# Cosine and sine loaded by tile, three projection slots asked for later, and a staging ring of three

### What is the reference?

```python
def _project(x, pos, norm1_g, w_in):
    h = _rmsnorm(x, norm1_g)
    z = h @ w_in
    qa = _rope(z[..., :o1].reshape(B, S, N_KV_A, GROUP_A, HEAD_DIM), pos)
    ka = _rope(z[..., o1:o2].reshape(B, S, N_KV_A, HEAD_DIM), pos)
    va = z[..., o2:o3].reshape(B, S, N_KV_A, HEAD_DIM)
    ...                                   # the same for three dilated groups qb, kb, vb
    return qa, ka, va, qb, kb, vb, jax.nn.sigmoid(z[..., o6:o7]), jax.nn.sigmoid(z[..., o7:])

def _prompt_layer(x, ...):
    qa, ka, va, qb, kb, vb, gate_a, gate_b = _project(x, pos, norm1_g, w_in)
    oa, _ = _banded_attention(qa, ka, va, sinks)
    state_a = jnp.stack([ka[:, S - rows_a:], va[:, S - rows_a:]], axis=2)
    for gi, (win, dil) in enumerate(DILATED_PAIRS):        # (128, 1), (512, 4), (2048, 16)
        ...                                                # attention over tokens d apart
        states_b.append(jnp.stack([kb[:, S - rows:, gi], vb[:, S - rows:, gi]], axis=2))
    ob = _merge_dilated(outs, lses, x.dtype)
    m = gate_a * (oa @ w_pa) + gate_b * (ob @ w_pb)
    x = x + m @ w_o
    gu = _rmsnorm(x, norm2_g) @ w_gu
    return x + (jax.nn.silu(gu[..., :D_FF]) * gu[..., D_FF:]) @ w_down, state_a, states_b
```

### What does the change do?

Three things change. Cosine and sine are loaded in four quarters of 512 columns, each asked for behind the input tiles of its quarter, and VectorE waits for the quarter that it uses. Projection slot one alone is asked for ahead of the first projection; slots two to four are asked for after the transposes of sequence 0. The staging ring has three buffers, and the sample's projections go through it, copied by VectorE instead of ScalarE. ScalarE's scratch row is placed in regions that other tiles use at other times, and the third staging buffer takes its space.

```diff
--- before.py
+++ after.py
@@ -169,7 +169,10 @@
 
-        self.ask(n + 9 - key[2] if key[1] == "a" and key[2] > 6 else n + 3)
+        if n:
+            self.ask(n + 9 - key[2] if key[1] == "a" and key[2] > 6 else n + 3)
+        else:
+            self.ask(0)
         return n
...
@@ -208,7 +211,9 @@
             self.ropes[s, "sz", i] = True
-            self.add("sz", 1.8, bank=self.xbank(), i=i, n=n, ncol=it["ncol"])
+            sg = self.sg
+            self.sg += 1
+            self.add("sz", 1.8, s=s, bank=self.xbank(), i=i, n=n, ncol=it["ncol"], sg=sg)
 
...
@@ -341,12 +346,14 @@
                 self.add("xload", **tiles[i])
-            self.add("trig", s=s)
+            self.add("trig", s=s, t=0)
 
...
                     self.add("xload", **tiles[i + 4])
+                    if (i + 4) % 4 == 3:
+                        self.add("trig", s=s, t=(i + 4) // 4)
 
...
@@ -361,6 +368,7 @@
             turn(16)
+            self.ask(3)
         for f in first:
...
@@ -466,7 +474,8 @@
                     if (s, g, n, part) == (0, 3, 0, 1):
-                        self.add("trig", s=1)
+                        for t in range(4):
+                            self.add("trig", s=1, t=t)
                     for j in range(4):
...
@@ -513,7 +522,7 @@
 A_COLS = (512, 256, 512, 256, 512, 256, 512, 512, 256)
-STORES = (["st%d" % i for i in range(2)] + ["yout%d" % j for j in range(4)] + ["newout", "ysout"]
+STORES = (["st%d" % i for i in range(3)] + ["yout%d" % j for j in range(4)] + ["newout", "ysout"]
           + ["bulk%d" % i for i in range(8)])
...
@@ -577,7 +586,6 @@
         stats = A.alloc(64, F32)
-        junk = A.alloc(1024, BF16)
         S_hT = A.alloc(8 * 16, BF16).rearrange("p (c t) -> p c t", c=8)
...
@@ -607,8 +615,9 @@
         rden = [region(85 + 2 * i, 512, F32) for i in range(2)]
-        stg = [region(89 + 2 * i, 512, F32) for i in range(2)]
+        stg = [region(89 + 2 * i, 512, F32) for i in range(3)]
         x0t = [region(kb, 1024, F32) for kb in (62, 66, 74, 78)]
+        junk0 = region(82, 1024, BF16)
         hn0 = [region(70 + 2 * i, 1024, BF16) for i in range(2)]
...
@@ -619,10 +628,11 @@
         g2b = region(44, 1024, F32)
+        junk = region(48, 1024, BF16)
         aT = region(50, 22 * 512, BF16).rearrange("p (c t) -> p c t", c=22)
...
         gfb = region(88, 1024, F32)
-        e_all = m1 + 93 * KB
+        e_all = m1 + 95 * KB
 
...
@@ -659,6 +669,7 @@
         S_y = A.alloc(1024, F32)
+        S_junk = A.alloc(1024, BF16)
         assert A.off <= e_all, ("sample phase does not fit", A.off, e_all)
...
@@ -673,8 +684,8 @@
                 end_q[it["s"]] = it["q"]
-            elif it["what"] == "ks" or (it["what"] == "v" and it["st"]):
-                end_sg[it["s"], it["sg"] % 2] = it["sg"]
+            elif it["what"] in ("ks", "sz") or (it["what"] == "v" and it["st"]):
+                end_sg[it["s"], it["sg"] % 3] = it["sg"]
         x0_end = max(it["h"] for it in ITEMS if it["what"] == "turn" and it["kind"] == "x0")
...
@@ -783,7 +794,7 @@
                     pe.wait_ge(*E.at("turn_" + s_turn["by"], s_turn["h"]))
-                claim(it["bank"], "sz", i)
+                claim(it["bank"], "stgd", it["sg"])
                 for c8 in range(8):
...
@@ -1088,7 +1099,7 @@
 
-            def norm(x, nid, npart=128):
+            def norm(x, nid, npart=128, junk=junk):
                 c = 4 * (nid % 16)
...
@@ -1100,7 +1111,7 @@
                     act.wait_ge(*E.at("x0_%d" % (i % 4), i))
-                    norm(x0t[i % 4][0:n, :], it["nid"], n)
+                    norm(x0t[i % 4][0:n, :], it["nid"], n, junk0)
                 elif kind == "x1":
...
@@ -1154,13 +1165,6 @@
                          ).then_inc(*E.hit("vcopy", (s, k, i)))
-
-            def sample_z(it):
-                i, n = it["i"], it["ncol"]
-                act.wait_ge(*E.at("szmm", i))
-                if i:
-                    act.wait_ge(*E.at("szo", (i - 1, len(SZ_COLS[i - 1]) - 1)))
-                act.copy(junk.bitcast(F32)[0:NS, 0:n], PB(it["bank"])[0:NS, 0:n]).then_inc(*E.hit("sz", i))
 
...
@@ -1260,7 +1264,7 @@
                 act.wait_ge(*E.at("s_x1", 1))
-                norm(S_xs[0:N, :], PLAN.nid + 1, N)
+                norm(S_xs[0:N, :], PLAN.nid + 1, N, S_junk)
                 turned_s(S_hT, "s_hT", 1)
...
@@ -1272,7 +1276,7 @@
                 act.wait_ge(*E.at("s_dn", 1))
-                norm(S_xs[0:N, :], PLAN.nid + 2, N)
+                norm(S_xs[0:N, :], PLAN.nid + 2, N, S_junk)
 
...
@@ -1292,8 +1296,6 @@
                     v_copy(it)
-                elif what == "sz":
-                    sample_z(it)
                 elif what == "scores":
...
@@ -1355,10 +1357,9 @@
                 r, t = it["r"], it["t"]
-                if ("trig", it["s"]) not in seen:
-                    seen.add(("trig", it["s"]))
-                    dve.wait_ge(*E.at("cos", it["s"]))
-                    dve.wait_ge(*E.at("sin", it["s"]))
+                if ("trig", it["s"], t) not in seen:
+                    seen.add(("trig", it["s"], t))
+                    dve.wait_ge(*E.at("trig%d" % t, (it["s"], "sin")))
                 dve.wait_ge(*E.at("zb", r))
...
@@ -1380,16 +1381,16 @@
 
-            def stage(it, n, kind, key):
+            def stage(it, n, kind, key, npart=128):
                 sg = it["sg"]
                 dve.wait_ge(*E.at(kind, key))
-                if sg >= 2:
-                    dve.wait_ge(*E.at("st%d" % (sg % 2), sg - 2))
+                if sg >= 3:
+                    dve.wait_ge(*E.at("st%d" % (sg % 3), sg - 3))
                 if it["s"] and ("st", it["s"]) not in seen:
...
                         dve.wait_ge(*E.at("yout%d" % j, 3))
-                dve.tensor_copy(stg[sg % 2][:, 0:n], PB(it["bank"])[:, 0:n]).then_inc(*E.hit("stgd", sg))
+                dve.tensor_copy(stg[sg % 3][0:npart, 0:n], PB(it["bank"])[0:npart, 0:n]).then_inc(*E.hit("stgd", sg))
 
...
@@ -1603,6 +1604,8 @@
                     stage(it, 128 * len(it["blocks"]), "kst", it["kq"])
+                elif what == "sz":
+                    stage(it, it["ncol"], "szmm", it["i"], NS)
                 elif what == "v" and it["st"]:
...
@@ -1796,17 +1799,18 @@
 
-            def trig(s):
-                if s:
+            def trig(s, t):
+                if s and t == 0:
                     sp.wait_ge(*E.at("mT", (3, 7)))
                     sp.wait_ge(*E.at("act", (3, 21)))
-                sp.dma_start(out=cosT, in_=c_cos).then_inc(*E.dma("cos", s))
-                sp.dma_start(out=sinT, in_=c_sin).then_inc(*E.dma("sin", s))
+                c = slice(t * 512, (t + 1) * 512)
+                sp.dma_start(out=cosT[:, c], in_=c_cos[:, c]).then_inc(*E.dma("trig%d" % t, (s, "cos")))
+                sp.dma_start(out=sinT[:, c], in_=c_sin[:, c]).then_inc(*E.dma("trig%d" % t, (s, "sin")))
 
...
                 out = state_out(k)[s]
-                src = stg[sg % 2][:, 0:128 * len(blocks)].rearrange("p (j h e) -> p j h e", j=len(blocks), h=2)
+                src = stg[sg % 3][:, 0:128 * len(blocks)].rearrange("p (j h e) -> p j h e", j=len(blocks), h=2)
                 h0 = 0 if k == 6 else 2 * (k % 2)
...
@@ -1816,10 +1820,10 @@
                 if len(blocks) == 1:
-                    sp.dma_start(out=dst, in_=src).then_inc(*E.dma("st%d" % (sg % 2), sg))
+                    sp.dma_start(out=dst, in_=src).then_inc(*E.dma("st%d" % (sg % 3), sg))
                 else:
                     sp.dma_start(out=dst.rearrange("p j h e -> p j (h e)"), in_=src.rearrange("p j h e -> p j (h e)")
-                                 ).then_inc(*E.dma("st%d" % (sg % 2), sg))
+                                 ).then_inc(*E.dma("st%d" % (sg % 3), sg))
 
...
@@ -1827,21 +1831,22 @@
                 if k == 6:
-                    dst, src = out[:, 1, :, :].rearrange("r h e -> r (h e)"), stg[sg % 2][:, 384:512]
+                    dst, src = out[:, 1, :, :].rearrange("r h e -> r (h e)"), stg[sg % 3][:, 384:512]
                 elif d == 1:
-                    dst, src = out[:, 1, :, :].rearrange("r h e -> r (h e)"), stg[sg % 2][:, 256:512]
+                    dst, src = out[:, 1, :, :].rearrange("r h e -> r (h e)"), stg[sg % 3][:, 256:512]
                 else:
...
                     dst = out[:, 1, :, :].rearrange("(i r) h e -> i r (h e)", r=d)[:, r0:r0 + 2, :]
-                    src = stg[sg % 2].rearrange("p (b f) -> p b f", b=2)
-                sp.dma_start(out=dst, in_=src).then_inc(*E.dma("st%d" % (sg % 2), sg))
+                    src = stg[sg % 3].rearrange("p (b f) -> p b f", b=2)
+                sp.dma_start(out=dst, in_=src).then_inc(*E.dma("st%d" % (sg % 3), sg))
 
...
                     sp.dma_start(out=dst, in_=src).then_inc(*E.dma("s_consts", i))
-                sp.wait_ge(*E.total("szo"))
+                for i in range(3):
+                    sp.wait_ge(*E.total("st%d" % i))
                 sp.dma_start(out=S_z[0:NS, :], in_=s_zd).then_inc(*E.dma("s_load", 0))
...
```

(14 more changed lines are left out.)

### What does the profiler show before the change?

How to read it: one execution, slowest core, us unless ns; L and a number is a source line. 1 busy time by engine, 2 the same in 40 slices (tenths; PEclk the granted TensorE clock), 3 DMA queues, 4 the chain that set the end, 5 groups by cost and what they waited for, 6 DMA issues and landing times.

```text
span 2710.9 us, 39038 instructions; the slowest of 8 cores (2685.1 to 2710.9 us)
## 1 busy us (share of the span) xinstructions
PE 2341.5 (86%) x12816; PEld 1206.2 (44%) x12816; DVE 1045.9 (39%) x1519; ACT 1072.8 (40%) x1945; POOL 433.5 (16%) x333
## 2 busy tenths in 40 slices
PE   2796888799999999899998888999999998973445
PEld 1464545444444444443665454444444444432322
DVE  3455665432232332423456654222313314125441
ACT  3453479934133252341554699321312203112111
POOL 1354332010100100102543321100101001000000
PEclk9898999999999999999999999999999999985558
DMA  7498653156585765659576743455656656453326
GB/s 191 79 115 116 123 91 69 43 201 223 184 260 180 244 215 196 229 190 222 138 161 175 144 94 102 156 187 194 220 181 228 205 165 240 159 185 129 121 69 229
DMA packets 83280, 450.69 MB, mean 166 GB/s; under 512 B 10178, under 2 KB 29458, under 8 KB 52658
## 3 DMA queue, kind: packets, MB, share of 16 engines
q1 hardware_dynamic: 74306, 390.36, 45.2%
q0 software_dynamic: 8784, 57.86, 12.9%
HBM read 460.61 MB, written 144.74 MB: 223 GB/s over the span
## 4 chain that ended last, share of the span: by engine, by line
PE 75%; DVE 8%; DMA 6%; issue 5%; ACT 4%; POOL 1%; DVEq 0%; POOLq 0%; SPq 0%; ACTq 0%
PE pbank L941 23%; PE pbank L955 11%; PE pbank L748 9%; PE pbank L889 8%; PE pbank L901 4%; PE pbank L925 4%; DMA pb<-arena 3%; PE pbank L775 3%; PE pbank L815 2%; DMA arena<-wb_b 2%; DVE arena L1539 1%; ACT arena L1195 1%; DVE arena L1425 1%; PE pbank L975 1%; DMA arena<-xp 1%
## 5 line engine op out<-in xcount | busy, mean ns | idle before, releaser
L941 PE MATMUL pbank<-arena 128*128 128x512 bf16 x2816 | 617.0, 381 | 8.4 <-DVE arena L1354 8.4
L941 PEld LDWEIGHTS pbank<-arena 128*128 128x128 bf16 x2816 | 275.6, 98 | 340.5 <-issue 16.9
L748 PE MATMUL pbank<-arena 128*128 128x512 bf16 x1344 | 330.7, 392 | 36.6 <-DVE arena L1354 28.4
L955 PE MATMUL pbank<-arena 128*128 128x512 bf16 x1408 | 305.2, 379 | 0.0
L1451 DVE TENSOR_TENSOR arena<-pbank,arena 128x512 bf16<-128x512 f32 x176 | 121.7, 692 | 468.7 <-PE pbank L941 451.7
L1093 ACT ACTIVATE arena<-arena 128x1024 bf16<-128x1024 f32 (+1 forms) x99 | 104.0, 1050 | 431.8 <-DVE arena L1460 287.8
L1211 ACT ACTIVATE arena<-pbank 128x512 f32<-128x512 f32 x176 | 105.1, 597 | 410.1 <-PE pbank L941 409.9
L1740 POOL TENSOR_TENSOR arena<-arena 128x512 bf16<-128x512 f32 x64 | 80.7, 1264 | 1117.8 <-DVE arena L1435 1117.8
L1170 ACT ACTIVATE arena<-pbank 128x512 bf16<-128x512 f32 (+1 forms) x400 | 235.6, 592 | 49.6 <-PE pbank L825 44.1
L889 PE MATMUL pbank<-arena 128*128 128x512 bf16 x1024 | 231.5, 379 | 0.0
L748 PEld LDWEIGHTS pbank<-arena 128*128 128x128 bf16 x1344 | 133.6, 101 | 186.1 <-issue 64.3
(11 more groups left out here) (150 smaller groups left out, 3021.3 us busy)
## 6 DMA issues: line engine op xcount, KB each, us to landing
arena<-wb_b SPq DMA_DIRECT2D x207, 1024.0 KB, 6.5
arena<-xp SPq DMA_DIRECT2D x64, 512.0 KB, 9.5
sb<-cb SPq DMA_DIRECT2D x32, 1022.0 KB, 9.5
wb_b<-wb POOLq DMA_DIRECT2D x23, 1024.0 KB, 16.2
yp<-arena POOLq DMA_DIRECT2D x32, 512.0 KB, 3.9
arena<-wb_b SPq DMA_DIRECT2D x18, 768.0 KB, 5.5
arena<-cb SPq DMA_DIRECT2D x48, 256.0 KB, 2.9
arena<-wa POOLq DMA_DIRECT2D x10, 1024.0 KB, 14.6
```

The source lines that it names most:

```text
L748: mm = pe.matmul(PB(it["bank"]), w[:, c8, it["c0"]:it["c0"] + 128], hT[:, c8, t * 512:(t + 1) * 512], start=(c8 == 0), stop=(c8 == 7))
L941: mm = pe.matmul(PB(bank), w[:, c8, c0 + (fc % 2) * 128:c0 + (fc % 2 + 1) * 128], h2T[:, c8, :], start=(c8 == 0), stop=(c8 == 7))
L955: mm = pe.matmul(PB(it["bank"]), aT[:, 8 * part + f, j * 128:(j + 1) * 128], w[:, f, :], start=(part == 0 and f == 0), stop=(part == 2 and ...
```

### How fast was the old version?

| | |
|---|---|
| time, median of 3 runs | 2711.15 us |
| profiled execution, its own time | 2713.06 us |
| span of its slowest core (core 6) | 2710.9 us |
| spans of the eight cores | 2685.1 to 2710.9 us |
| busy in the span: TensorE, weight load, VectorE, ScalarE, GpSimd | 86%, 44%, 39%, 40%, 16% |
| chain that ended last: TensorE, VectorE, DMA | 75%, 8%, 6% |
| transfers (hardware queue, software queue), share of 16 engines' span | 45.2%, 12.9% |
| transfers of input tiles still being issued | until 78.5 us |
| the first projection from slot two begins | 120.4 us |
| first and last weight cast of phase B issued | 98.1 and 469.5 us |

### What was expected?

The prediction took loads to bound the start and store waits to lie on the first sequence's chain, with the end moving with that sequence: 2711 - 16 + 2 - 12 = 2685 us, between 2668 and 2702 us.

### What happened to the run time?

Change in run time: -0.56%.

The kernel after takes 2696.09 us (median) beside 2711.17 us before: the ratio is 0.9944, 95% interval 0.9925 to 0.9964, so about 15 us less (0.0056 of 2711 us). The forecast was 2685 us, between 2668 and 2702 us. The profiled execution took 2690.81 us; its slowest core is now core 2.

A forecast was written before the change was run, and what follows sets the result against it.

The forecast's parts named there:

- the start: Kernel start, bound by loads: fifth x tile at about 27 us, first projection at about 31 us, some 16 us saved.
- the ring: Staging of keys and values, first sequence: a third buffer hides part of four store waits, credited 12 us.
- the slots: Projection slots two to four, asked for later behind the first weight cast: slot two up to 3 us late, 2 us taken back.
- 78 us of waits: First sequence: four chain waits for key and value stores, 34.1, 12.5, 9.6 and 21.9 us, 78 us together.
- moving the sample's projections from ScalarE to VectorE: Second sequence: neither engine bounds it, so nothing was counted for the move.
- The slower case of the prediction: Postponed slots reach TensorE late and lengthen the backlog ahead of the stores, by more than both savings: about 2724 us.

### Why was the prediction right in sign and size of the start, and wrong on the ring?

**The main cause of the 15 us is the start,** where three casting loads of weight slots no longer stand beside the input tiles. The prediction said that the fifth input tile would land at about 27 us and the first projection begin at 31 us, 16 us earlier; they came at 26.1 and 30.1 us, and the start is 16.0 us ahead in the median of the cores. With the two edits of the start alone the kernel was 12 to 15 us early in its trace, 14.9 us at 2267 us like the whole change, and 11 us shorter in its time (ratio 0.9961, 0.9943 to 0.9979). So the start accounts for the whole measured gain, within what the measurements can tell apart.

**Which half of it.** The prediction put cosine and sine and the slots side by side, without a share for each. With the slots alone postponed the start was 12.2 us early, with cosine and sine by quarters alone 2.7 us, and the latter kernel's time was not different from before (1.0014, 0.9989 to 1.0038). So it was mostly the casting loads on GpSimd's queue that held the tile up, and little the 2 MB ahead of it in its own queue. The transfer engines had no free time from 8 to 44 us before (101% busy), and the casting loads' share of them fell from 18.5 to 6.5 us: 12.0 us less for the 12.2 us that were won.

**The slots cost nothing that shows.** The prediction took 2 us back because they would come late. By 183 us the whole change had lost 0.2 us, the start alone 1.2 and the slots alone 0.6 (cores 0 to 5), all within the 2 us by which such marks scatter.

**The third staging buffer: the step that failed.** The prediction credited it with 12 us of the waits for stores. From 183 to 286 us, where the stores wait, the kernel after won 1.1 us and the kernel with two buffers and the same start 0.5 us, so the third buffer shows 0.6 us, within the scatter. The prediction had the cause in view, since it said that the casts are paced by the rotations and press closer together, but it took that for a reduction and not for the whole answer. What the runs showed is this. The first store waits for the casts: on seven of the eight cores of the kernel after it landed within 1.1 us of the last cast issued behind it (at 246.6 and 246.3 us on the slowest core), and with six casts moved away the key stores of the slowest core landed in at most 3.2 us instead of 42.9. The third buffer lets VectorE make one more copy before it must wait. The rotations behind that copy let GpSimd issue one more cast, three instead of two, and the first store then waits for that too: 42.9 us instead of the 34.1 us of before. It is the cast that used to be issued when the first store had landed, and with it the second wait, 9 to 12 us long on seven of the eight cores, vanished: what the first wait gained in length the second one lost. With just that one cast done later the first store took 31.0 us, and the kernel was 11.8 us further ahead behind the stores.

How much of the 12 us the buffer would bring without this is not shown, as no run moves the cast with two buffers. With three buffers and that cast later the kernel is 14.1 us further ahead behind the stores than with two buffers and the cast in place (28.7 less 14.6), and the traces allow an estimate of the buffer's part. Ahead of the copy that waits longest VectorE stood 15 us (median of the cores) with two buffers and 10 us with three buffers and that cast later, with two casts issued meanwhile in both. So the buffer itself would be worth 5 to 6 us, about the 6.3 us that lie between two staged copies (215.1 and 221.4 us in the kernel after), and the rest of the 14.1 us is the moved cast's own.

Slowness of the stores' own small packets is out as a cause: the same stores took 2.3 to 3.2 us without casts beside them.

The prediction also read its 78 us of waits from the slowest core alone. The other seven cores had 29 to 53 us of them among the longest pieces of their chains, so even a full success of the ring would have been smaller than it looked.

The Trainium skill, "DMA: Bandwidth & Descriptors", section "Queues, rings and completion order", says that an engine takes turns between the queues that have work, a whole packet at a time. The trace agrees in part: in each of the stretches 224 to 234 and 234 to 244 us of the kernel after, its transfer records hold 48 packets of the casts and 48 of the stores, but from 205 to 210 us 19 of the casts and 100 of the stores. From 203 to 247 us a packet of the casts lasts 0.888 x 44 us x 16 / 320 = 2.0 us in the mean, one of the stores 0.061 x 44 us x 16 / 1491 = 0.03 us. Where they go turn for turn, the stores get next to nothing.

**Sequence 1.** The prediction counted nothing for moving the sample's projections from ScalarE to VectorE, on the ground that neither bounds the second sequence. But the sample's first projection now goes through the staging ring at the very beginning of the sequence, and with it came the wait for the four output stores of sequence 0, which used to stand later. VectorE, which works in order, stood 7.1 us and TensorE 7.3 us behind it; the kernel went from 15.6 to 11.3 us early. With a wait for VectorE's own last norm in its place the loss was 0.3 us. Taken core by core, the kernel after lost 4.3 us there, and the kernels with the start alone, the quarters alone or the slots alone at most 0.3 us in the median, so the wait accounts for all of it. By 1527 us 3.9 us came back, 3.1 us core by core (1.1 to 7.6 us on single cores); with the start alone, where the ring has two buffers, 3.3 us came back, but only 0.9 us core by core. What gives them back is open: no run isolates it. That this part came out near nothing, as counted, is luck: a loss of 4 us met a gain of about the same size.

So the forecast of 2685 us missed the 2696 us by 11 us. By the marks the ring brought 1.1 of its 12 us; the slots lost 0.2 of their 2 us, and 2.0 us were lost after 286 us for which the prediction had no term, so that these two cancel. The range held because it had room for a ring worth nothing (2711 - 16 + 2 = 2697 us). The slower case of the prediction, about 2724 us if the slots came late, is given there without a sum, and nothing of it came.

### What carries over to other kernels?

A deeper buffer may not shorten a wait for a transfer where the waiting engine also paces the traffic that the transfer stands in, as here: ask what the freed engine will let others issue next, and into which queue. Large casting transfers beside small stores were the thing to move first; by the marks behind the stores one of them was worth 12 us, and six of them 22 us (10 and 16 us of the kernel's time), at no cost in bytes. When an operation is moved into a shared ring, look at the waits that the ring's first use of a phase carries, since they move with it to wherever the operation stands.

### What did the runs show of the hardware?

A key store of 256 KB took 2.3 to 3.2 us from issue to landing with no cast beside it and up to 42.9 us with three 1 MB casts and a slot's load issued behind it. The 16 transfer engines were 97% busy meanwhile (203.6 to 246.6 us), so a busy share near one doesn't say that the traffic on which the kernel waits is moving: of 5.5 MB in that stretch, 0.74 were the stores' queue. At the start, where all 16 engines were busy (101% from 8 to 44 us), what counted was the engines' time and not the queue: taking 1.5 MB away from a tile's own queue brought its load 3 us, taking three casting loads (2 MB as written) off the other queue brought 12 us. By the profile 1 MB cost 5.9 us of all engines in the casting queue and 3.1 us in the other.
